# One MoE layer step: the shared expert's gate and up products of all tiles ahead of its down products

### What is the reference?

```python
scores = jax.nn.sigmoid(t @ w_router)
# ... group-limited top 8 -> gates (tokens x 64)
hg = jnp.einsum('td,edf->tef', t, w_eg)
hu = jnp.einsum('td,edf->tef', t, w_eu)
a = jax.nn.silu(hg) * hu * gates[:, :, None]
routed = jnp.einsum('tef,efd->td', a, w_ed)
shared = jnp.dot(jax.nn.silu(jnp.dot(t, w_sg)) * jnp.dot(t, w_su), w_sd)
return routed + shared
```

### What does the change do?

On TensorE the ten halves of the gate-and-up products come first, with the routing products and the transpositions of tiles 0 to 2 between them; the four large down products follow behind the first selection of rows. The transposed activations of tiles 2 and 3 get buffers of their own (`aT_more`), so that their copies wait for no down product. VectorE forms the gated products of tiles 1 to 4 earlier and scales the four down products at the end, one after the other. GpSimd issues the gathers of the first two items ahead of all four additions of shared rows.

```diff
--- before.py
+++ after.py
@@ -311,6 +311,7 @@
         act_t = view(M + 5888, (2, EF))
         act_a = view(M + 6400, (2, EF))
         aT = view(M + 6912, (2, 2, P))
+        aT_more = view(M + 9472, (2, 2, P))
         Y = view(M + 7424, (2, D))
 
         w_qkv = view(W, (KD, 1024))
@@ -511,6 +512,10 @@
         LIST_STEP = 3
         ADA_BANK = (1, 2, 1, 2, 3, 7, 3, 7, 3, 7, 7, 7)
 
+        def aT_of(n, par):
+
+            return aT_more[:, n - 2] if isinstance(n, int) and n in (2, 3) else aT[:, par]
+
         def seg(n, rows):
 
             return mod[0:rows, n * D:(n + 1) * D]
@@ -804,12 +809,10 @@
                 pool.dma_start(sums[n * P:n * P + P, :], Y[:, n % 2, :],
                                accum_op=ALU.add).then_inc(s_ysh[n % 2], 16)
 
-            add_shared(0)
-            add_shared(1)
             gather(0, 0)
-            add_shared(2)
             gather(1, 1)
-            add_shared(3)
+            for n in range(4):
+                add_shared(n)
             for w in range(N_ST):
                 gather(w + 2, w % 2)
                 if w == 0:
@@ -1160,7 +1163,7 @@
                 for f in range(2):
                     for k in range(2):
                         for c, m, q in cols:
-                            ins = mm(bank[2 + f][c:c + m, :], aT[:, par, k, c:c + m], dn_w[q][:, k, f * 512:(f + 1) * 512],
+                            ins = mm(bank[2 + f][c:c + m, :], aT_of(n, par)[:, k, c:c + m], dn_w[q][:, k, f * 512:(f + 1) * 512],
                                      start=(k == 0), stop=(k == 1), tile_position=(0, c))
                 ins.then_inc(s_dm, 1)
 
@@ -1199,11 +1202,11 @@
             router(3)
             shared_gu(1, 0)
             router(4)
+            shared_gu(1, 1)
             pe.wait_ge(s_scr, 1)
             a_transposes(0, ROWS[0], 0)
-            pe.wait_ge(s_x2, 10)
-            down(0, [(0, P, 2)], 0)
-            shared_gu(1, 1)
+            shared_gu(2, 0)
+            shared_gu(2, 1)
 
             pe.wait_ge(s_msk, 1)
             pe.wait_ge(s_ones, 1)
@@ -1216,13 +1219,15 @@
             for t in range(NT):
                 ins = mm(bank[7][0:NE, 321:385], ones16[:, 0:NE], msk[:, t, :], start=(t == 0), stop=(t == NT - 1))
             ins.then_inc(s_posm, 1)
-            shared_gu(2, 0)
+            a_transposes(1, ROWS[1], 1)
+            shared_gu(3, 0)
             pe.wait_ge(s_perm, 1)
             pe.wait_ge(s_h2Ts, NT)
             mm(bank[4][0:1, 8:8 + NE], const("ecol", rows=NE), perm, start=True, stop=True).then_inc(s_erm, 1)
-            a_transposes(1, ROWS[1], 1)
-            down(1, [(0, P, 2)], 1)
-            shared_gu(2, 1)
+            shared_gu(3, 1)
+            a_transposes(2, P, 0)
+            shared_gu(4, 0)
+            shared_gu(4, 1)
 
             def listed_before():
 
@@ -1309,16 +1314,14 @@
                     down(n + j, LOOP_LANES[j], (j + NT) % 2)
 
             select(0, 0, select_tiles(0))
-            shared_gu(3, 0)
-            a_transposes(2, P, 0)
+            pe.wait_ge(s_x2, 10)
+            down(0, [(0, P, 2)], 0)
+            select(1, 1, select_tiles(1))
+            a_transposes(3, P, 1)
+            down(1, [(0, P, 2)], 1)
             down(2, [(0, P, 2)], 0)
-            select(1, 1, select_tiles(1))
-            shared_gu(3, 1)
             pe.wait_ge(s_erank, 1)
-            shared_gu(4, 0)
-            a_transposes(3, P, 1)
             x_transposes(0, 0)
-            shared_gu(4, 1)
             down(3, [(0, P, 2)], 1)
             for w in range(N_ST):
                 item(w)
@@ -1451,9 +1454,9 @@
 
             def aT_copy(n, R, par):
                 act.wait_ge(s_aT, n + 1)
-                if not (isinstance(n, int) and n < 2):
+                if not (isinstance(n, int) and n < 4):
                     act.wait_ge(s_dm, n - 1)
-                A(aT[:, par, :, 0:R], bank[6][:, 0:256].rearrange("p (k r) -> p k r", k=2)[:, :, 0:R],
+                A(aT_of(n, par)[:, :, 0:R], bank[6][:, 0:256].rearrange("p (k r) -> p k r", k=2)[:, :, 0:R],
                   ACT.Copy).then_inc(s_aTs, 1)
 
             def y_sample():
@@ -1481,15 +1484,15 @@
             act.wait_ge(s_rm, NT)
             for t in (3, 4):
                 A(scores[0:ROWS[t], t, :], bank[7][0:ROWS[t], t * NE:(t + 1) * NE], ACT.Sigmoid).then_inc(s_scr, 1)
+            gate_sigmoid(1, P, 1)
             aT_copy(0, P, 0)
-            gate_sigmoid(1, P, 1)
+            gate_sigmoid(2, P, 0)
             aT_copy(1, P, 1)
-            gate_sigmoid(2, P, 0)
+            gate_sigmoid(3, P, 1)
             aT_copy(2, P, 0)
-            gate_sigmoid(3, P, 1)
+            gate_sigmoid(4, NS, 0)
             aT_copy(3, P, 1)
             xT_copy(0, 0)
-            gate_sigmoid(4, NS, 0)
 
             def item(w, par, first=False):
                 n = w + NT
@@ -1872,6 +1875,7 @@
             ch.link(TT(cmp2, cmp2, const("before").rearrange("p (a b) -> p a b", b=8).unsqueeze(1).broadcast_to([P, NT, 8, 8]), ALU.mult))
             ch.link(TT(cmp, cmp, cmp2, ALU.add))
             ch.link(V.tensor_reduce(rank, cmp, AX_X, ALU.add))
+            gated(1, P, 1)
 
             ch.link(TS(rank, rank, 3.5, NEG, ALU.is_gt, ALU.mult))
             ch.link(TT(g8, g8, rank.rearrange("p t g -> p (t g)").unsqueeze(2).broadcast_to([P, 40, 8]), ALU.add))
@@ -1886,8 +1890,6 @@
             TT(msk, rep, const("rowok").unsqueeze(2).broadcast_to([P, NT, NE]), ALU.mult).then_inc(s_msk, 1)
             dve.wait_ge(s_msk, 1)
 
-            y_shared(0)
-
             ch.link(TT(gates, scores, msk, ALU.mult))
             ch.link(V.tensor_reduce(gsum[:, 0:NT], gates, AX_X, ALU.add))
             ch.link(TS(gsum[:, 0:NT], gsum[:, 0:NT], 1e-30, None, ALU.max))
@@ -1913,7 +1915,7 @@
                 V.tensor_copy(erank, bank[4][0:1, 8:8 + NE]).then_inc(s_erank, 1)
                 dve.wait_ge(s_erank, 1)
 
-            gated(1, P, 1)
+            gated(2, P, 0)
             rank_table()
 
             ch.link(TT(gates, gates, gsum[:, 0:NT].unsqueeze(2).broadcast_to([P, NT, NE]), ALU.mult))
@@ -2031,15 +2033,13 @@
 
             choose_packed(0)
             choose_packed(1)
-            y_shared(1)
-            gated(2, P, 0)
+            gated(3, P, 1)
             rows_of(0, 0)
+            gated(4, NS, 0)
             choose_packed(2)
-            y_shared(2)
             rows_of(1, 1)
-            gated(3, P, 1)
-            gated(4, NS, 0)
-            y_shared(3)
+            for n in range(4):
+                y_shared(n)
 
             def item(w, par, second, first=False):
                 n = w + NT
```

### Where does the old version spend its time?

How to read it: one execution, slowest core, us unless ns; L and a number is a source line. 1 busy time by engine, 2 the same in 40 slices (tenths; PEclk the granted TensorE clock), 3 DMA queues, 4 the chain that set the end, 5 groups by cost and what they waited for, 6 DMA issues and landing times.

```text
span 997.4 us, 13835 instructions
## 1 busy us (share of the span) xinstructions
PE 867.5 (87%) x4863; PEld 409.8 (41%) x4863; DVE 347.5 (35%) x1014; ACT 199.3 (20%) x362; POOL 157.8 (16%) x133
## 2 busy tenths in 40 slices
PE   3998999989998999899999989899879696998960
PEld 2676654554464444333333333233333242333420
DVE  2334235445447334332233222232322231332326
ACT  4100111211120122122222212122212121222113
POOL 0000190000000121122211122211211221211120
PEclk9799999989999999899999999999989897999995
DMA  9987621155468799799999999999999999998936
GB/s 329 344 300 265 177 98 53 45 219 180 176 231 305 247 391 336 256 381 359 385 374 367 382 386 383 378 363 362 392 398 381 369 385 350 388 374 311 376 71 256
DMA packets 70236, 302.33 MB, mean 303 GB/s; under 512 B 10020, under 2 KB 15348, under 8 KB 45062
## 3 DMA queue, kind: packets, MB, share of 16 engines
q1 hardware_dynamic: 48184, 206.43, 53.3%
q0 software_dynamic: 14208, 38.40, 15.2%
q10 hardware_dynamic: 7776, 56.63, 14.1%
HBM read 279.52 MB, written 35.22 MB: 316 GB/s over the span
## 4 chain that ended last, share of the span: by engine, by line
PE 43%; DMA 41%; DVE 7%; issue 3%; SPq 3%; DVEq 1%; ACT 1%; POOLq 0%; ACTq 0%
DMA moe_sums<-arena 20%; DMA arena<-in_w_exp_up 17%; PE bank L1141 13%; PE bank L1163 6%; PE bank L1088 6%; PE bank L937 5%; DMA arena<-in_w_ada 4%; PE bank L915 3%; PE bank L869 2%; PE bank L853 2%; SPq L535 1%; PE bank L1152 1%; DVEq L1989 1%; PE bank L1108 1%; DVE arena L1831 1%
## 5 line engine op out<-in xcount | busy, mean ns | idle before, releaser
L1141 PE MATMUL bank<-arena 128*32 128x512 f32 (+2 forms) x1616 | 358.7, 612 | 29.4 <-DMA arena<-in_w_exp_up 29.1
L1141 PEld LDWEIGHTS bank<-arena 128*32 128x32 f32 (+2 forms) x1616 | 119.4, 136 | 226.7 <-issue 223.2
L1163 PE MATMUL bank<-arena 128*32 128x512 f32 (+2 forms) x808 | 174.4, 596 | 4.1 <-ACT arena L1456 2.1
L793 POOL DMA_INDIRECT moe_sums<-arena x44 | 75.7, 1720 | 409.3 <-DVE arena L2030 375.1
L1163 PEld LDWEIGHTS bank<-arena 128*32 128x32 f32 (+2 forms) x808 | 57.8, 133 | 85.4 <-issue 81.1
L1469 ACT ACTIVATE arena<-arena 128x1024 f32<-128x1024 f32 x44 | 54.7, 1242 | 157.8 <-DVE arena L1831 157.6
L1830 DVE TENSOR_TENSOR arena<-bank,arena 128x512 f32<-128x512 f32 x48 | 33.3, 693 | 145.1 <-PE bank L1163 136.4
L1819 DVE TENSOR_TENSOR arena<-arena,bank 128x256 f32<-128x256 f32 x48 | 20.3, 423 | 178.1 <-ACT arena L1450 178.1
L869 PEld LDWEIGHTS bank<-arena 128*128 128x128 f32 (+1 forms) x440 | 55.6, 194 | 47.2 <-issue 35.8
L869 PE MATMUL bank<-arena 128*128 128x128 f32 (+1 forms) x440 | 62.9, 287 | 12.3 <-DVE arena L1584 10.6
L781 POOL DMA_INDIRECT arena<-h_rows,arena x46 | 47.6, 1036 | 88.7 <-DVE arena L2010 74.7
(11 more groups left out here) (254 smaller groups left out, 599.7 us busy)
## 6 DMA issues: line engine op xcount, KB each, us to landing
arena<-in_w_exp_gate SPq DMA_DIRECT2D x64, 1024.0 KB, 13.1
arena<-in_w_exp_up SPq DMA_DIRECT2D x64, 1024.0 KB, 34.9
arena<-in_w_exp_down ACTq DMA_DIRECT2D x54, 1024.0 KB, 11.8
arena<-in_w_ada SPq DMA_DIRECT2D x12, 2048.0 KB, 13.0
arena<-in_w_exp_down SPq DMA_DIRECT2D x10, 1024.0 KB, 17.2
arena<-in_w_in SPq DMA_DIRECT2D x2, 2048.0 KB, 24.4
arena<-in_w_in SPq DMA_DIRECT2D x1, 4096.0 KB, 19.9
moe_sums<-arena POOLq DMA_DIRECT2D x8, 512.0 KB, 5.2
```

What stands on the lines that cost most here:

```text
L793: pool.indirect_dma_start(out=sums, out_offset=bass.IndirectOffsetOnAxis(ap=sidx[:, par:par + 1], axis=0), in_=Y[:, (par + NT) % 2, :], in ...
L1141: ins = mm(out[c:c + m], xT[:, k, c:c + m], gu_w[q][:, :, k, :], start=(k == 0), stop=(k == KD - 1), tile_position=(0, c))
L1163: ins = mm(bank[2 + f][c:c + m, :], aT[:, par, k, c:c + m], dn_w[q][:, k, f * 512:(f + 1) * 512], start=(k == 0), stop=(k == 1), tile_posi ...
```

### How long did it take before?

| what | value |
| --- | --- |
| device time, three runs | 997.36, 998.44, 1001.34 us (median 998.44) |
| span of the profiled execution | 997.4 us |
| TensorE busy in matmuls | 867.5 us, 87% |
| VectorE, ScalarE, GpSimd busy | 347.5, 199.3, 157.8 us |
| mean DMA rate over the span | 303 GB/s |
| a plain addition of shared rows (512 KB) to `moe_sums`, issue to landing, median | 5.2 us |

### Faster or slower?

The edit hardly moved the run time (+0.42%).

The changed kernel takes 1001.5 us (median of 14 runs, 997.51 to 1007.23), the kernel before 996.67 us (14 runs, 993.96 to 1001.34). The ratio is 1.0042, with a 95% interval of 1.0025 to 1.0059: the change costs about 4.2 us.

A forecast was written before the change was run, and what follows sets the result against it. From 356.1 us the weight stream was taken to set the pace, with DMA share 0.98 to 0.99. The sum was 998.4 - 1.2 - 2 = 995.2 us, rounded to 995.5, range 990.5 to 1001.5 us.

The forecast's parts named there:

- about 2.9 us: Shared down products nearly back to back through two banks: new TensorE waits on VectorE's 0.69 + 0.60 us scalings, about 2.9 us.
- the way to the other side: Shared-row additions amid advanced loads land in 10.95 us, not 5.2; first item some 6 us late, 1004 us; slower chance 0.10.
- The rival, additions that land late beside the advanced loads: Additions landing in 10.95 us hold two Y buffers, delaying third and fourth scaling and sample rows; 1004 us; slower chance 0.10.
- within 0.5%: Whole kernel: the outcome of a time within 0.5%, given a chance of 0.62.
- It is worth more to start it earlier: After 356.1 us the weight stream sets the pace, so starting it earlier beats shortening TensorE's work; 2 us kept.
- 1.2 for the first item: Net of removed stalls (about 4.1 us) and new waits: first item's product starts near 344.4 instead of 345.57 us.
- 2 for the loads: Shared expert's slot frees earlier, load near 325.5 instead of 342.14 us; 5 MB into 4.5 us idle DMA, 2 us kept.

The follow-up runs named there:

- the earlier pair: Changed kernel with released loads held until the fourth shared down product, 999.18 us; changed kernel with tile 2's own buffer, loads early, 994.13 us; kernel before 996.24 us.

### Why was the prediction wrong?

The forecast was 995.5 us, a little faster than the 998.4 us of the three runs known then (14 runs put the kernel before at 996.67 us). The kernel became slower by 0.42%, 4.2 us. That 1001.5 us is still the end of the stated range is owed to the high figure that it was counted from: the range ended 0.3% above that, and the measured loss is 0.42%.

**The main cause.** The change lets 5 MB of expert weights be loaded 17 us earlier, and at the same moment moves the additions of the shared rows to HBM into that stretch. There the first addition of 512 KB takes 12.91 us to land; before it took 5.3 us. The scaling of the third tile needs the buffer of the first and waits 8.42 us; the fourth down product stalls for 5.14 us, and then takes 6.67 us instead of 3.67 us, with TensorE's granted clock at 0.54. The first routed item starts 48.5 us after the end of the router's products, instead of 42.3 us. With the loads held until the fourth down product is done, the same addition lands in 5.9 us. With the loads early and the rows of the third tile in a buffer of their own, its scaling waits for no addition: the first item starts at 41.0 us, and the time is 0.9983 [0.9967, 0.9999] and in a second run 0.9973 [0.9955, 0.9991] of the kernel before. So this one wait costs 0.6 to 0.7%, and it turned a small gain into the loss.

**The step that failed: "about 2.9 us" of new waits.** The prediction priced the back-to-back down products by the 1.3 us scaling between them alone, and put the wait of the third scaling for its buffer at nothing; it named the late landing only as the way to the other side. With a buffer of its own for the third tile's rows, the three stalls of the later down products are 1.41, 1.54 and 0.65 us, 3.6 in all, near the forecast, and the first item's start, 41.0 us after the router, is what the prediction had (344.4 us, which is 41.3). Without that buffer the last of these stalls is 4.5 us longer and the product behind it 3.0 us slower, by start to start: the 7.5 us between 41.0 and 48.5. The forecast contradicted itself here: it moved 5 MB of loads into a stretch and left the landing time of the transfers there as it had been with the DMA engines at a share of 0.73. The trace before had shown otherwise: its fourth addition, issued 5.3 us after the loads that the change advances, took 10.2 us.

**The rival, additions that land late beside the advanced loads, was right in its main step.** It had the addition land like a scatter, in 10.95 us (measured 12.91), the first item start 6 us late (measured 6.2) and the time 5.6 us above the figure it was counted from (measured 4.2). Of the waits that it named, for the third and the fourth scaling and the sample rows, only that of the third came. The clock loss, 3.0 of the 7.5 us, was not foreseen. No more than the 0.10 for a time slower by over 0.5% was left for it, when the numbers that speak for it stood in the same rows; that the measured 0.42% falls into the 0.62 for "within 0.5%" is no merit of the sum.

The Trainium skill, in "DMA: Bandwidth & Descriptors", section "Queues, rings and completion order", says that each DMA engine takes turns between the queues it has work for. The trace fits that: the addition and the loads come from two queues, and the first addition took 5.3 us before and 12.91 us beside the loads. The turns themselves are not shown here. In "TensorE: Matmul & The Clock Gate", section "What's actually happening", the Trainium skill says that the clock is half or full, by how busy the array has been. The trace agrees: 0.16 us of work in 5.3 us, and then the same eight products in 6.67 us instead of 3.67 us at a granted clock of 0.54.

**The gathers ahead of the additions are not the cause.** With GpSimd's order put back in the changed kernel the first addition still took 10.4 us, and the first gather, now amid the loads, stalled TensorE for 10.72 us: the ratio was 1.0123 [1.0087, 1.0158].

**"It is worth more to start it earlier": borne out by the times, its working not shown.** With the third tile's buffer in both kernels and the first item at 41.0 us in both, loads held until 41.4 us after the router's end gave 1.0038 [1.0021, 1.0056], and loads that went out at 21.6 us gave 0.9973 [0.9955, 0.9991]: 0.65%, about 6.5 us, where the prediction kept 2. Yet against the kernel before the early loads gain only 2 to 3 us, near the 3.2 us of the forecast (1.2 for the first item, 2 for the loads). That it is these two terms that made the gain is not shown: with the loads held, which then went out 2.4 us later than before, the first item also started 1.3 us earlier, and the kernel was 3.8 us slower. One thing that counts against the change is seen: in the first 22 us after the router the DMA engines moved 252 GB/s instead of 292 GB/s in the changed kernel: the first addition, issued 11.4 us after the router's end before, now comes at 27.5 us, and the first load that needs the experts' ranks goes out 0.7 us later (18.2 instead of 17.6 us). That the DMA engines set the pace afterwards fits the loss of the changed kernel: the rates behind that stage are equal before and after (364 and 366, then 372 and 372 GB/s), and the 2.05 MB less that the changed kernel had moved by 100 us after the router are 5.5 us at 372 GB/s, against 4.2 us measured.

**What stays open.** Where the 6.5 us between held and early loads come from. The bytes moved by 100 us after the router account for 1.2 us of them, and the two profiled executions do not show the rest: from the router's end they took 696.3 us (held) and 696.8 us (early). The one was the fastest run of its kernel, the other the slowest, so that the difference rests on the medians of 11 and 12 runs and on the earlier pair (999.18 us held, 994.13 us early, 10 runs each).

### What carries over to other kernels?

Where a change fills idle DMA time, ask what becomes of the other transfers of that stretch; here the first addition went from 5.3 us to 12.91 us and a gather held TensorE for 10.72 us. List those on which an engine waits (a buffer to be freed, a gather) and price them as such transfers ran under full load, one by one, and not by a median over both cases. A ring of two buffers, emptied by DMA, is long enough only for the landing time of the stretch it stands in. And where spans of single executions differ by as much as the effect, count time and bytes from a fixed point just ahead of the change; here that sized the stalls within 2 us, and did not explain the gain of the early loads.

### What did the runs show of the hardware?

A 512 KB addition to HBM landed in 5.3 us where the DMA engines had idle time, in 10.2 us behind five loads of 1 MB in the kernel before, and in 12.91 us amid the advanced loads. A stall of 5.14 us was followed by a product that took 3.0 us longer, at a granted clock of 0.54, while stalls of 1.41 and 1.55 us left their products at 3.67 us. The part before the change, identical in all kernels, ended between 297.0 and 303.1 us in the profiled executions, a scatter larger than the change's effect.
